# A rest part moved to GpSimd, 28 plain float32 blocks turned three-pass, one silu per up tile

### What does this kernel compute?

```python
h = rmsnorm(x, norm1_g)
proj = h @ w_in                                     # a1, a2, z, xbc, dt, u, v
...                                                 # conformer conv, SSD, gMLP
gates = jax.nn.sigmoid(h @ w_gate + b_gate).reshape(n, t, N_BRANCH, D_MODEL)
mixed = gates[:, :, 0] * y_a + gates[:, :, 1] * y_b + gates[:, :, 2] * y_c
x = x + mixed @ w_o
h2 = rmsnorm(x, norm2_g)
up = h2 @ ffn_w_up
ag, av = up[..., :D_FF], up[..., D_FF:]
agc, new_hist_ffn = causal_dwconv(hist_ffn, ag, ffn_conv_w, ffn_conv_b)
x = x + (jax.nn.silu(agc) * av) @ ffn_w_down
```

### What does the change do?

In units 21 to 41, and in 44, 47, ... 62, the one plain block becomes three-pass, so plain blocks are left in units 0 to 3 and 12 to 20 only. In the 30 units of `POOL_BLOCK` (these, and 65 and 68) GpSimd computes the rest part of the first block, and VectorE those of the other three; TensorE waits for both before the pass over the rest parts. ScalarE writes the high part of all four blocks. GpSimd also takes both parts of the hidden rows of each up tile, high copy (from ScalarE) and low part (from VectorE). The bias of the FFN conv moves from the silu to the first tap, so that one silu covers both halves of a tile.

```diff
-SPLIT_BLOCKS = [0] * 4 + [4] * 8 + [3] * 30 + [4, 4, 3] * 7 + [4] * 12
+SPLIT_BLOCKS = [0] * 4 + [4] * 8 + [3] * 9 + [4] * 54
+POOL_BLOCK = [u for u in range(21, 69) if u < 42 or u % 3 == 2]
@@ split_lo (VectorE)
-                cols = slice((UB - SPLIT_BLOCKS[u]) * BANK, UB * BANK)
+                cols = slice((UB - SPLIT_BLOCKS[u] + (u in POOL_BLOCK)) * BANK, UB * BANK)
                 e.tensor_tensor(w_part(u, 1)[:, cols], raw(u)[:, cols],
                                 w_part(u, 0)[:, cols].bitcast(F32), ALU.subtract).then_inc(w_lo_done, 1)
+        def pool_lo(e, u):
+            if u in POOL_BLOCK:
+                e.wait_ge(w_hi, HI_COUNT[u])
+                e.tensor_tensor(w_part(u, 1)[:, 0:BANK], raw(u)[:, 0:BANK],
+                                w_part(u, 0)[:, 0:BANK].bitcast(F32), ALU.subtract).then_inc(sem("w_lo_pool"), 1)
@@ gpsimd
+            def hidden_parts(t):
+                pool.wait_ge(sem("f_hid"), t + 1)
+                part = slice(UPB * t, UPB * (t + 1))
+                pool.tensor_copy(hid[:, 0, part], hid_f[:, part]).then_inc(sem("f_hi"), 1)
+                pool.wait_ge(sem("f_hi"), t + 1)
+                pool.tensor_tensor(hid[:, 1, part], hid_f[:, part], hid[:, 0, part].bitcast(F32), ALU.subtract)\
+                    .then_inc(sem("f_lo"), 1)
-            slots(pool, None, plan)
+            for t, e in enumerate(up_end):
+                plan.setdefault(e + 4 - (t == len(up_end) - 1), []).insert(0, lambda t=t: hidden_parts(t))
+            slots(pool, lambda u: pool_lo(pool, u), plan)
@@ scalar: lines_f, silu_f, hi_f
                 for r in range(UPB):
-                    act.activation(cv_f[:, t % 2, r], ln[:, r, 0:n_f], ACT.Copy,
+                    act.activation(cv_f[:, t % 2, r], ln[:, r, 0:n_f], ACT.Identity, bias=param("ffn_b", UPB * t + r),
                                    scale=param("ffn_w", (UPB * t + r) * FKW)).then_inc(sem("f_first"), 1)
             def silu_f(t):
                 act.wait_ge(sem("f_conv"), UPB * (t + 1))
-                for r in range(UPB):
-                    cv = cv_f[:, t % 2, r]
-                    act.activation(cv, cv, ACT.Silu, bias=param("ffn_b", UPB * t + r)).then_inc(sem("f_silu"), 1)
-            def hi_f(t):
-                act.wait_ge(sem("f_hid"), t + 1)
-                part = slice(UPB * t, UPB * (t + 1))
-                act.activation(hid[:, 0, part], hid_f[:, part], ACT.Copy).then_inc(sem("f_hi"), 1)
+                cv = cv_f[:, t % 2]
+                act.activation(cv, cv, ACT.Silu).then_inc(sem("f_silu"), 1)
@@ tensor, unit(u)
                     if wp and first_split < UB:
                         pe.wait_ge(w_lo_done, HI_COUNT[u])
+                        if u in POOL_BLOCK:
+                            pe.wait_ge(sem("w_lo_pool"), POOL_BLOCK.index(u) + 1)
@@ vector: hidden, hidden_lo
-                dve.wait_ge(sem("f_silu"), UPB * (t + 1))
+                dve.wait_ge(sem("f_silu"), t + 1)
-            def hidden_lo(t):
-                dve.wait_ge(sem("f_hid"), t + 1)
-                dve.wait_ge(sem("f_hi"), t + 1)
-                part = slice(UPB * t, UPB * (t + 1))
-                dve.tensor_tensor(hid[:, 1, part], hid_f[:, part], hid[:, 0, part].bitcast(F32), ALU.subtract)\
-                    .then_inc(sem("f_lo"), 1)
```

More of the change, by code:

```diff
@@ L892, in _ @@
                 plan.setdefault(e + 3 - early, []).append(lambda t=t: silu_f(t))
-                plan.setdefault(e + 4 - early, []).insert(0, lambda t=t: hi_f(t))
             plan.setdefault(END["down0"] + 1, []).append(first_squares)
@@ L1646, in _ @@
                 plan.setdefault(e + 3 - early, []).append(lambda t=t: hidden(t))
-                plan.setdefault(e + 4 - early, []).append(lambda t=t: hidden_lo(t))
             plan.setdefault(END["down0"] + 1, []).append(lambda: residual("down", 0))
```

### What does the profiler show before the change?

One profiled execution on the slowest core, in us unless ns is written; L12 is line 12 of the kernel. 1 busy time (PEld: TensorE's weight loads), 2 busy tenths in 40 slices (PEclk: granted clock), 3 DMA queues, 4 the chain that ended last, 5 costly groups with the idle time before them and its releaser, 6 DMA issues.

```text
span 349.4 us, 4082 instructions; the slowest of 8 cores (345.1 to 349.4 us)
## 1 busy us (share of the span) xinstructions
PE 323.6 (93%) x1424; PEld 205.3 (59%) x1424; DVE 273.1 (78%) x412; ACT 220.2 (63%) x321; POOL 60.1 (17%) x90
## 2 busy tenths in 40 slices
PE   0699899999999999799997999999899999999994
PEld 0225489989899755255654555555455555555562
DVE  1462952998999886989839998995788989899961
ACT  2353823715723699683468556664599999999851
POOL 0000148912984000700000420100000000000010
PEclk9969989998999999899999999999999999999999
DMA  7999992604203379977999589799999999999701
GB/s 191 276 336 345 237 344 68 201 0 143 102 0 110 134 251 281 310 299 234 302 323 369 230 288 311 244 302 329 292 316 338 335 343 343 334 351 336 278 0 33
DMA packets 15252, 86.10 MB, mean 246 GB/s; under 512 B 2572, under 2 KB 3940, under 8 KB 5689
## 3 DMA queue, kind: packets, MB, share of 16 engines
q1 hardware_dynamic: 13652, 82.41, 70.6%
q10 hardware_dynamic: 1579, 3.43, 3.6%
HBM read 84.22 MB, written 1.61 MB: 246 GB/s over the span
## 4 chain that ended last, share of the span: by engine, by line
PE 56%; DVE 16%; ACT 15%; issue 8%; DMA 4%; SPq 1%; ACTq 0%; DVEq 0%
PE ps L998 26%; PE ps L1024 10%; ACT w_hi_part L516 7%; PE ps L980 7%; DVE w_lo L319 7%; DMA work<-in_x_pre 4%; DVE more_lo L319 2%; PE ps L1058 2%; PE ps L1132 2%; PE ps L1020 2%; PE ps L1038 1%; SPq L360 1%; DVE cscr L1405 1%; DVE work L1578 1%; ACT tok L814 1%
## 5 line engine op out<-in xcount | busy, mean ns | idle before, releaser
L319 DVE TENSOR_TENSOR w_lo<-w_raw,w_hi_part 128x1536 fp32r<-128x1536 f32 (+1 forms) x59 | 119.9, 2046 | 18.7 <-ACT w_hi_part L516 18.4
L516 ACT ACTIVATE w_hi_part<-w_raw 128x1536 fp32r<-128x1536 f32 (+1 forms) x59 | 98.8, 1687 | 19.8 <-PE ps L998 12.9
L998 PE MATMUL ps<-w_hi_part,br 128*70 128x512 f32 x234 | 67.6, 427 | 0.0
L998 PE MATMUL ps<-w_hi_part,xs_main 128*70 128x512 f32 (+1 forms) x172 | 54.6, 458 | 0.0
L998 PEld LDWEIGHTS ps<-w_hi_part,br 128*70 128x70 f32 x234 | 32.0, 140 | 27.0 <-issue 10.7
L1024 PE MATMUL ps<-xs_pre,w_hi_part 128*128 128x390 f32 x160 | 41.8, 342 | 0.6 <-DVE work L1394 0.6
L980 PE MATMUL ps<-w_raw,xs_f 128*128 128x512 f32 (+1 forms) x64 | 33.8, 647 | 7.9 <-DVE xs_f L1289 7.9
L998 PEld LDWEIGHTS ps<-w_hi_part,xs_main 128*70 128x70 f32 (+1 forms) x172 | 28.4, 169 | 20.4 <-issue 10.1
L319 DVE TENSOR_TENSOR more_lo<-more_raw,w_hi_part 128x1536 fp32r<-128x1536 f32 (+1 forms) x12 | 23.6, 1977 | 10.5 <-ACT w_hi_part L516 10.5
L1024 PEld LDWEIGHTS ps<-xs_pre,w_hi_part 128*128 128x128 f32 x160 | 29.3, 189 | 1.2 <-DVE work L1394 0.9
L1024 PE MATMUL ps<-xs_pre,w_lo 128*128 128x390 f32 x80 | 27.2, 340 | 0.0
(11 more groups left out here) (243 smaller groups left out, 446.7 us busy)
## 6 DMA issues: line engine op xcount, KB each, us to landing
w_raw<-in_weights SPq DMA_DIRECT2D x62, 1024.0 KB, 12.9
more_raw<-in_weights SPq DMA_DIRECT2D x12, 1024.0 KB, 11.1
work<-in_x_pre SPq DMA_DIRECT2D x1, 1560.0 KB, 12.5
w_raw<-in_weights SPq DMA_DIRECT2D x4, 256.0 KB, 6.2
gates<-in_b_gate ACTq DMA_DIRECT2D x1, 840.0 KB
rows<-in_rows SPq DMA_DIRECT2D x1, 536.0 KB, 28.0
h_pre<-in_x_main SPq DMA_DIRECT2D x1, 512.0 KB, 5.7
b_tok<-in_state_ssm ACTq DMA_DIRECT2D x1, 512.0 KB, 10.3
```

The costliest lines, as they stand in the source:

```text
L319: e.tensor_tensor(w_part(u, 1)[:, cols], raw(u)[:, cols], w_part(u, 0)[:, cols].bitcast(F32), ALU.subtract).then_inc(w_lo_done, 1)
L516: act.activation(w_part(u, 0)[:, cols], raw(u)[:, cols], ACT.Copy).then_inc(w_hi, 1)
L998: mm = pe.matmul(acc[ACC[name]][0:lhs.shape[-1]], lhs, w_part(u, wp)[:, j * BANK:(j + 1) * BANK], start=(k == 0 and (wp, xp) == PASSES[0] ...
```

### What were the times without the change?

| what | before |
|---|---|
| time, median of 2 runs | 351.74 us (351.68 to 351.8) |
| time of the profiled execution; span of its slowest core | 351.18 us; 349.4 us |
| spans of the 8 cores | 345.1 to 349.4 us |
| busy PE, DVE, ACT, POOL | 323.6, 273.1, 220.2, 60.1 us |
| HBM read | 84.22 MB, 246 GB/s over the span |
| ScalarE silu of a half up tile (line 835) | 22 of 346 ns |
| ScalarE copy of a tile's hidden rows (line 840) | 11 of 315 ns |

### What was predicted before the run?

TensorE was taken as the bound in units 26 to 41 and, at 72 of 75 us, in the up stage; 3.6 - 0.6 + 2.2 = 5.2 us off 351.7 gave 346.5 us, 80% range 342.8 to 350.5.

### Faster or slower?

The kernel now needs 4.4% more time.

The changed kernel takes 367.26 us (median of 12 runs), against 351.51 us for the kernel before (10 runs): 1.0436 times as long, 95% interval 1.0414 to 1.0458. The range of the prediction ended at 350.5 us. The profiled execution took 367.18 us, and the span of its slowest core is 365.3 us, against 349.4 us.

A forecast was written before the change was run, and what follows sets the result against it.

The forecast's parts named there:

- its three blocks at their old length: Units 21 to 41: VectorE keeps its three blocks; GpSimd was seen busy 7 of 54 us from 186 to 240 us.
- TensorE is the bound: From 186 to 240 us, units 26 to 41: TensorE is never idle, while ScalarE is busy 31 of 54 us.
- The saving of 0.17 us a block: Units 21 to 41: each block turned from plain (0.86 us) to three-pass (0.69 us) gives TensorE back 0.17 us.
- ScalarE's longer high part: ScalarE pays 427 ns more a unit, covered by its idle time except where the high part is on a latency chain.
- TensorE's 3.6 us: The 0.17 us of TensorE time saved per block, counted over the 21 units 21 to 41.
- such places: Two places where the high part stands on a latency chain; 0.6 us taken off the gain for them.
- The up stage: From 240 to 315 us: VectorE and ScalarE some 0.3 us a tile lighter, 3.2 us over eleven tiles, counted as 2.2.
- The hidden rows: Per up tile, VectorE loses a subtraction of 298 ns and ScalarE a copy of 315 ns.
- The way to a slower kernel that the prediction named: GpSimd's operation becomes 3.5 us or slows VectorE; TensorE waits 0.6 us in 21 units; near 359 us, chance 0.06.

### Why was the prediction wrong?

The forecast was 346.5 us, a gain of 5.2; the kernel takes 367.26, a loss of 15.8.

**The main cause: GpSimd's new work was taken out of VectorE's time.** The prediction put the rest parts on GpSimd at no cost: it held GpSimd for a free engine because it was busy 7 of 54 us, and left VectorE its three blocks at their old length. This is the step that failed. With the rest parts of the 30 units computed by nobody (TensorE multiplies by those of the next block again), and all else as changed, the kernel took 350.44 us, so GpSimd's computing them is worth 16.8 us, more than the whole loss. The trace shows GpSimd's subtractions and VectorE's instructions with two SBUF inputs excluding each other: an instruction of VectorE goes from 0.75 to 1.83 us, or GpSimd's from 1.27 to 2.88. Nobody has to wait for GpSimd for this to cost time: 30 subtractions on GpSimd whose results are not used, added to the kernel before, took it from 351.25 to 360.39 us and raised VectorE's 128x1536 subtraction from 1797 to 1888 ns in one group and from 1754 to 2064 in the other; 30 fills of 0.95 us in their place left it at 1790 and 1769.

The Trainium skill, "SBUF — State Buffer", section "Who interferes with whom", says that VectorE instructions with two SBUF inputs contend with a GpSimd instruction that reads SBUF, not with one that only writes. By that rule the added work had to slow VectorE or be slowed by it, and the trace agrees for these subtractions.

From the second group of the chunk states' matmuls to the first transposes after `w_o` (units 17 to 41), the medians over the cores of a profile are:

| us | stage | VectorE busy | TensorE idle |
|---|---|---|---|
| before | 98.3 | 85.6 | 1.9 |
| changed: rest parts on GpSimd | 106.7 | 93.6 | 9.1 |
| rest parts on VectorE | 106.9 | 96.8 | 9.8 |
| rest parts by nobody | 98.7 | 86.0 | 4.7 |

VectorE runs 113 instructions in this stage in all four. On every core of the changed kernel, each gap of TensorE of 0.3 us or more here ends with a result of VectorE, none with a rest part of GpSimd. Two of them on its slowest core (the idle time in brackets), and the only one before:

```profile
187.53 0.73 PE L1051 MATMUL ps<-consts,work 70*128 70x70 f32 x4 [3.39 <-DVE work L1543]
...
235.37 0.73 PE L1051 MATMUL ps<-consts,gates 70*128 70x70 f32 x4 [5.15 <-DVE gates L1565]
```

```profile
185.45 0.47 PE L1038 MATMUL ps<-consts,work 70*128 70x70 f32 x4 [1.86 <-DVE work L1530]
```

**VectorE had nothing to give.** From 186 to 240 us it was busy 50.35 of 54 us; of its idle time in the whole stage, 5.9 us lie in one earlier wait for ScalarE. One block's rest part costs VectorE 2289 - 1797 = 492 ns, by its groups before (from 105 us on):

```profile
L319 DVE TENSOR_TENSOR w_lo<-w_raw,w_hi_part 128x1536 fp32r<-128x1536 f32 x30 | 53.3, 1797 | 5.3 <-ACT w_hi_part L516 5.2
L319 DVE TENSOR_TENSOR w_lo<-w_raw,w_hi_part 128x2048 fp32r<-128x2048 f32 x21 | 48.1, 2289 | 9.2 <-ACT w_hi_part L516 9.0
...
L319 DVE TENSOR_TENSOR more_lo<-more_raw,w_hi_part 128x1536 fp32r<-128x1536 f32 x7 | 12.3, 1754 | 7.8 <-ACT w_hi_part L516 7.8
```

Put on GpSimd, where it takes 1.27 us undisturbed, the same rest part makes VectorE's other instructions longer, by 8.0 us in all over the 21 units, 0.38 us each. The exchange brought nothing in this stage: 106.7 us with the rest parts on GpSimd, 106.9 with them on VectorE.

**"TensorE is the bound" was half true.** TensorE had no gap from 186 to 240 us, but VectorE stood only 3.65 us behind it. The saving of 0.17 us a block was sized right (0.86 to 0.69 us), and so was ScalarE's longer high part (1906 ns). Yet with the rest parts computed by nobody the kernel took 350.44 us, 0.8 less than before: TensorE's 3.6 us came back, most of them as waits (4.7 us idle, not 1.9), which end with results of VectorE. At one of these, 2.62 us in place of 1.86, ScalarE's longer high part stands ahead of VectorE in the chain; for such places the forecast had taken off 0.6 us. Only with VectorE relieved of another block in 21 units did the stage fall to 96.0 us. The second step that failed is to take a busy engine for the only limit, and to count its saving without asking how far off the next limit is.

**The up stage** was forecast to gain 2.2 us. With no rest parts on GpSimd the spacing of the last nine up tiles falls from 6.09 to 5.82 us, 2.2 us over eight steps; but the way into the stage loses 0.8 us, so the whole gains 1.4 us with the rest parts computed by nobody, and 0.9 with VectorE computing them. That the 2.2 agrees is luck: it was counted for eleven tiles, and ScalarE's part of it left out that a first tap with the bias takes 440 ns and not 348, twice a tile. With the rest parts on GpSimd the stage loses 1.3 us; 30 unused subtractions on GpSimd, added to the kernel before, lengthen it from 74.3 to 76.5 us by themselves.

**The hidden rows were counted as leaving two engines, not as arriving at a third.** GpSimd takes its work in order: at 330.52 us it had a rest part (2.95 us), then two parts of 2.32 and 2.41 us, and TensorE waited for them in the down projection:

```profile
335.83 1.15 PE L1011 MATMUL ps<-w_hi_part,hid 128*70 128x512 f32 x4 [1.57 <-POOL hid L512]
338.32 1.13 PE L1011 MATMUL ps<-w_hi_part,hid 128*70 128x512 f32 x2 [1.34 <-POOL hid L514]
```

From the last up tile to the second half of the down projection that cost 4.9 us, 16.7 in place of 11.9: 2.9 us of waiting, and most of the rest in matmuls at half the clock (0.50 from 338 to 342 us). With the two parts back on ScalarE and VectorE the stage takes 11.8 us; so it does with the hidden rows left on GpSimd but the rest parts taken off it.

**The way to a slower kernel that the prediction named** was the right kind, a GpSimd instruction stretched by a busy VectorE or slowing it. It was given 6% and 359 us; by its own figures, 21 waits of 0.6 us less the 3.6 us saved, it comes to 360.7. The trace of before had the evidence, in GpSimd's conv taps: the addition of 0.40 us takes 2.55 us where two subtractions of VectorE start with it, and the two halves of `h_pre`, whose mean of 1798 ns was read as a price, overlap a subtraction of VectorE. GpSimd, then VectorE, in the kernel before (start, duration, instruction):

```profile
85.59 0.40 POOL L431 TENSOR_TENSOR ca<-tap_product,ca 128x100 f32<-128x100 f32 x1
...
86.71 2.55 POOL L431 TENSOR_TENSOR ca<-tap_product,ca 128x100 f32<-128x100 f32 x1
...
197.34 3.56 POOL L486 TENSOR_TENSOR h_pre<-h_pre,dec 128x512 f32<-128x512 f32 x2 [50.08 <-PE ps L1209]
```

```profile
86.71 4.70 DVE L319 TENSOR_TENSOR w_lo<-w_raw,w_hi_part 128x2048 fp32r<-128x2048 f32 x2 [1.05 <-ACT w_hi_part L516]
...
197.93 2.06 DVE L319 TENSOR_TENSOR w_lo<-w_raw,w_hi_part 128x1536 fp32r<-128x1536 f32 x1 [0.34 <-ACT w_hi_part L516]
```

### What carries over to other kernels?

GpSimd was no relief here for a full VectorE, as both read SBUF: price the moved instruction by its shortest case in the trace (1.27 us), and take VectorE's time for part of it as spent (here 0.38 us a block, to save 0.49). A group of instructions of equal shape with a wide spread of durations is a sign of something shared; look at the timelines of both engines before taking its mean for a price. And before counting a saving on the busiest engine, see how far behind the second stands in the same stretch: here 3.65 of 54 us, and nearly the whole saving ended there.

### What did the runs show of the hardware that was not expected?

GpSimd can be held off for long behind VectorE instructions in a row, even by some that start after it. In the changed kernel a rest part of 1.27 us took 5.93 us from 194.22 on, while VectorE, from 195.25 on, went through two subtractions and a smaller one (GpSimd, then VectorE):

```profile
194.22 5.93 POOL L327 TENSOR_TENSOR w_lo<-w_raw,w_hi_part 128x512 fp32r<-128x512 f32 x1 [2.69 <-ACT w_hi_part L534]
```

```profile
195.25 3.42 DVE L320 TENSOR_TENSOR w_lo<-w_raw,w_hi_part 128x1536 fp32r<-128x1536 f32 x2
198.58 0.44 DVE L1472 TENSOR_TENSOR br<-br_f,br 128x280 fp32r<-128x280 f32 x1
```

A GpSimd instruction that reads nothing slowed VectorE too, in one place. A tensor-by-scalar instruction of VectorE on 70x512, with one SBUF tensor in and one out, took 0.54 us in the kernel before and 1.33 us beside one of the 30 fills, on all eight cores, while the fills left the subtractions at their old length.

Behind waits the clock was often lower. After TensorE had waited 5.15 us for VectorE, to 235.37 us, its granted clock was 0.57 in the next 4 us, mostly the lower of its two levels (1.2 GHz of 2.4); after the waits for GpSimd's hidden rows it was 0.50 in one stretch of 4 us and 0.72 in the next, and on this core, though not by the median of all, 1.1 us are lost behind the matmul that adds the residual. The changed kernel by stretch (length; busy us and count of matmuls, weight loads, VectorE, ScalarE, GpSimd; granted clock, DMA share, GB/s):

```profile
235.00:239.00 4.00, 3.63 (x13) 2.33 (x14) 4.00 (x4) 2.50 (x3) 0.23 (x1) 0.57 0.83 281
...
338.00:342.00 4.00, 3.68 (x9) 2.14 (x10) 2.41 (x1) 0.81 (x1) 3.05 (x3) 0.50 0.00 0
342.00:346.00 4.00, 4.00 (x13) 1.79 (x12) 2.29 (x1) 1.10 (x1) 0.00 (x0) 0.72 0.00 0
```

The length of the wait alone does not settle it. With 30 fills on GpSimd added to the kernel before, the clock of the slowest core was 0.65 from 186 to 190 us, after a wait of 2.65 us; with the rest parts computed by nobody, a wait of 2.62 us at the same place left the slowest core at 1.00. Within one profile the cores differ too: in the first of these the clock fell behind this wait on six of eight cores, in the second on four, and in the kernel before, after 1.86 us, on one.
